# Reordering the expert stage of a mixer and product-key expert layer: dot s+1 ahead of diagonal s, later routing, queries between steps

## The chip, the cores and the metric

The kernel runs as one program on 8 cores of one Trainium2 chip. Each core computes 64 of the 512 tokens. The metric is the device time in microseconds of the slowest core; smaller is better. Times are medians over runs.

## The reference

One layer: four token mixers side by side (pooling, chunked attention, sliding-window attention, spatial gating), an output projection, a layer norm, and then a feed-forward part made of experts that are looked up by product keys, with a second layer norm. The change touches only the lookup part, cut here to what matters:

```python
def peer_ffn(x, w_q, sub_keys, expert_u, expert_v):
    q = (xt @ w_q).reshape(n_tok, PEER_HEADS, 2, D_SUBKEY)                  # 8 heads
    sc = jnp.einsum('thzd,hznd->thzn', q, sub_keys)
    top_v, top_i = lax.top_k(sc, PEER_TOPK)                                 # 16 of 128, twice
    cand_s = top_v[:, :, 0, :, None] + top_v[:, :, 1, None, :]              # 256 sums
    best_s, pos = lax.top_k(cand_s, PEER_TOPK)                              # 16 of 256
    e_idx = jnp.take_along_axis(cand_i, pos, axis=-1)                       # of 16384 experts
    gate = jax.nn.softmax(best_s, axis=-1)
    hidden = jnp.einsum('pd,pkd->pk', xb, expert_u[idx])
    act = jax.nn.gelu(hidden, approximate=False)
    return jnp.einsum('pk,pkd->pd', g * act, expert_v[idx])
```

Each token has 8 heads x 16 experts, and each expert is a row of U and a row of V of 1024 float32 numbers each.

## The kernel before, in words

All engines run programs written out by hand, ordered by semaphores. A core's 64 tokens with two heads fill the 128 partitions, so a "pair" hp (0 to 3) is two heads, and a pair has 16 "steps" s, one expert per partition and step: 64 steps in all.

After the mixers and the first norm, the expert stage runs as follows.

- TensorE makes for each pair the queries (`q`, line 621: 16 matmuls, each recorded twice in the trace), their transposition (`qT`, 629) and the key scores (`sc`, 639). ScalarE evacuates `q` and `qT` from PSUM (708). The order of these jobs among the first steps on TensorE is the table `ROUTING`.
- VectorE's `route(hp)` (1009 to 1044 and 983 to 993) takes the top 16 keys of both halves and the top 16 sums. It writes the numbers of the first eight experts halfway (`experts_at`, first call), then the gate input (1042), then the numbers of the other eight. `gates(hp)` (1049, 1050) normalizes the gates once ScalarE has made the exponential (783).
- GpSimd (POOL) issues for each step one indirect DMA (1160): 128 rows of 8 KB, U and V of one expert for each partition, into slot s % 8 of a ring of `RING` = 8 slots in `w_place`. Gather s waits until step s - 8 is multiplied (`y_done`), and every eighth one until its experts are known. The last two steps are split: first the U rows of steps 62 and 63, then V of 62, then V of 63 in two parts.
- For each step VectorE makes `dot(s)` (1058): U rows times x, summed to `hidden`; ScalarE makes the gelu (789); VectorE makes `weigh(s)` (1068), the diagonal matrix of gate times activation, in one of `DIAGS` = 4 buffers; TensorE multiplies it with the V rows (660, eight records a step) and accumulates y in PSUM.
- Near the end TensorE runs matmuls on an identity whose results nobody reads, to keep its clock up (680): three ahead of the wait of each of steps 58 to 62, and five more behind step 62's wait for its diagonal.
- Behind the last step come the statistics (1089, 1091), the exchange between the halves, the second norm, and the store.

On VectorE the order before is: `route(0)`, `gates(0)`, then for each pair dot and diagonal of its first `AHEAD` = 4 steps, `route` of the next pair, the other 12 steps, and `gates` of the next pair.

The first eight slots fill while route(0) still runs: the weights for the queries, the keys and everything else loaded by the sync queue are in SBUF by then.

Of the kernel before, what the change touches and what calls it, by code (L numbers as in the profile page):

```python
# [65 lines left out]
def offsets(fields):  # L66
    at, where = 0, {}
    for name, width in fields:
# [15 lines left out]
AHEAD = 4  # L84
# [4 lines left out]
ROUTING = (("q", 0), ("qT", 0), ("sc", 0), ("x1", 0), ("x1", 1), ("ln2", 0), ("ln2", 1), ("y", -1), ("q", 1), ("q", 2), ("q", 3), ("y", 0), ("y", 1), ("qT", 1), ("sc", 1), ("y", 2),  # L89
           ("qT", 2), ("sc", 2), ("y", 3), ("qT", 3), ("sc", 3))  # L90
# [53 lines left out]
def layer_program(nc, early_in, late_in, rows_ln2_in, x_rolled, w_in, w_out, wq, keys, experts, out):  # L144
    with ExitStack() as ctx:
# [181 lines left out]
        def bank(name):  # L327
            return psum[:, JOB_AT[name] % BANKS, :]
# [67 lines left out]
        def _(pe):  # L396
# [285 lines left out]
            for s in range(AHEAD, STEPS):  # L682
# [22 lines left out]
        def _(act):  # L705
# [80 lines left out]
            def gelus(hp, ks):  # L786
                for s in range(hp * TOPK + ks.start, hp * TOPK + ks.stop):
                    act.wait_ge(dot_done, s + 1)
                    nc.scalar.activation(active[:, s:s + 1], hidden[:, s:s + 1], ACT.Gelu).then_inc(gelu_done, 1)  # L789
# [5 lines left out]
            for i in range(2):  # L795
                evac(("ln2", i), ln2_sb[:, i, :], bank(("ln2", i)))
            queries(1)
            gate_exponentials(0)
            gelus(0, slice(0, 1))
            queries(2)  # L800
            gelus(0, slice(1, 2))
            queries(3)
            transposed_queries(1)
            gelus(0, slice(2, 3))
            transposed_queries(2)
            gelus(0, slice(3, AHEAD))
            transposed_queries(3)
            gate_exponentials(1)
            gelus(0, slice(AHEAD, TOPK))
            for hp in range(1, PAIRS - 1):  # L810
                gelus(hp, slice(0, AHEAD))
                gate_exponentials(hp + 1)
                gelus(hp, slice(AHEAD, TOPK))
            gelus(PAIRS - 1, slice(0, TOPK))
# [6 lines left out]
        def _(dve):  # L821
# [250 lines left out]
            def experts_of(hp, ks):  # L1072
                for s in range(hp * TOPK + ks.start, hp * TOPK + ks.stop):
                    dot(s)
                    weigh(s)

            route(0)
            gates(0)
            evacuated(dve, ("x1", 1))
            for hp in range(PAIRS - 1):  # L1080
                experts_of(hp, slice(0, AHEAD))
                route(hp + 1)
                experts_of(hp, slice(AHEAD, TOPK))
                gates(hp + 1)
            experts_of(PAIRS - 1, slice(0, TOPK))


# [197 lines left out]
```

## Time and profile before

| what | value |
|---|---|
| median of 3 runs | 300.9 us (300.04 to 302.24) |
| profiled execution | 301.37 us |
| span of its slowest core (core 5) | 299.6 us |
| spans of the eight cores | 297.5 to 299.6 us |
| mean granted TensorE clock, by core | 0.739 to 0.768 |
| bytes moved by the profiled core | 93.20 MB, 311 GB/s over the span |
| dots (line 1058), 64 | 78.3 us busy, 1223 ns each |
| diagonals (line 1068), 64 | 27.6 us busy, 432 ns each |
| weighted rows (line 660), 512 records | 104.0 us busy |

The span runs from the first to the last instruction of a core; what the execution has more lies around it. In the profile PE is TensorE's matmul side and PEld its weight loads, DVE is VectorE, ACT is ScalarE, POOL is GpSimd. In the page's slices each digit is a busy share in tenths. A window row gives the stretch, its length, the busy time of PE, PEld, DVE, ACT and POOL with the number of instructions, then the granted clock, the mean busy share of the 16 DMA engines, and GB/s. A timeline row gives start, duration, engine, line and operation, and in brackets how long the engine was idle ahead of it and what ended that.

### The profile page before, as it was taken

The numbers are of one execution on the slowest core, as the hardware profiler recorded it, in microseconds if no ns is written. First come the engines' busy times: TensorE is split into PE (matmuls) and PEld (weight loads), VectorE is DVE, ScalarE is ACT, GpSimd is POOL, SyncE is SP. The second block draws the span as 40 slices with busy tenths as digits, with TensorE's granted clock in tenths as the row PEclk, the third lists the DMA queues.
The fourth block names the chain that finished last, engine by engine and source line by source line (L and its number), as shares of the span: only waits on it lengthen the run. The fifth ranks groups of instructions, "written<-read, shape, count | busy, mean of one in ns | idle before, by whom it ended". The sixth has DMA issues, their size and how long they took to land.

```text
span 299.6 us, 3270 instructions; the slowest of 8 cores (297.5 to 299.6 us)
## 1 busy us (share of the span) xinstructions
PE 210.2 (70%) x1193; PEld 119.9 (40%) x1193; DVE 170.2 (57%) x465; ACT 52.7 (18%) x146; POOL 86.6 (29%) x90
## 2 busy tenths in 40 slices
PE   8799999998796982575562485576085645756882
PEld 8686548676553750222220231232032312323551
DVE  3780102722193549886569876447986564464563
ACT  2341102830130513110011210002210000000011
POOL 2000302200045031287331174423046343235200
PEclk9999999999997586588555577555558565555798
DMA  6999999996969999699999999999999999999971
GB/s 164 315 362 322 348 357 339 318 339 221 302 206 273 335 337 343 235 308 306 330 340 346 341 343 345 335 336 336 352 307 324 357 329 336 334 349 342 337 259 35
DMA packets 12435, 93.20 MB, mean 311 GB/s; under 512 B 1538, under 2 KB 1538, under 8 KB 3076
## 3 DMA queue, kind: packets, MB, share of 16 engines
q0 software_dynamic: 9520, 67.11, 66.5%
q1 hardware_dynamic: 2820, 25.76, 26.1%
q8 instruction: 9, 0.15, 0.2%
q10 hardware_dynamic: 80, 0.13, 0.1%
q14 instruction: 6, 0.05, 0.0%
HBM read 92.73 MB, written 0.26 MB: 310 GB/s over the span
## 4 chain that ended last, share of the span: by engine, by line
DMA 41%; PE 38%; DVE 9%; issue 6%; POOL 2%; ACT 2%; SPq 1%; ACTq 0%
DMA w_place<-in_experts,expert 38%; PE psum L660 7%; PE psum L621 6%; PE psum L434 6%; PE psum L441 6%; DMA w_place<-in_w_in 3%; PE psum L577 2%; POOL w_place L1160 2%; PE psum L488 2%; DVE diag L1068 1%; PE psum L465 1%; PE psum L596 1%; PE psum L680 1%; SPq L347 1%; ACT active L789 1%
## 5 line engine op out<-in xcount | busy, mean ns | idle before, releaser
L660 PE MATMUL psum<-w_place,diag 128*64 128x256 f32 x512 | 104.0, 552 | 73.3 <-DVE diag L1068 72.4
L1160 POOL DMA_INDIRECT w_place<-in_experts,expert x67 | 78.3, 1169 | 146.0 <-PE psum L660 106.8
L1058 DVE SCALAR_TENSOR_TENSOR o_place<-w_place,x 128x1024 f32<-128x1024 f32 x64 | 78.3, 1223 | 39.2 <-DMA w_place<-in_experts,expert 39.1
L660 PEld LDWEIGHTS psum<-w_place,diag 128*64 128x64 f32 x512 | 43.9, 189 | 130.4 <-DVE diag L1068 109.2
L1068 DVE TENSOR_SCALAR diag<-ident,active,gate 128x64 f32<-128x64 f32 x64 | 27.6, 432 | 20.9 <-ACT active L789 20.6
L789 ACT ACTIVATE active<-hidden 128x1 f32<-128x1 f32 x64 | 13.1, 204 | 142.6 <-DVE o_place L1058 140.2
L621 PE MATMUL psum<-q_place,o_place 128*64 128x256 f32 x128 | 19.1, 445 | 3.6 <-issue 3.2
L434 PE MATMUL psum<-w_place,x_place 128*128 128x256 f32 (+1 forms) x80 | 20.3, 406 | 1.8 <-DMA w_place<-in_w_in 1.4
L441 PE MATMUL psum<-x_place,w_place 128*128 128x128 f32 (+2 forms) x80 | 18.0, 382 | 0.0
L434 PEld LDWEIGHTS psum<-w_place,x_place 128*128 128x128 f32 x80 | 14.8, 190 | 6.5 <-DMA w_place<-in_w_in 2.0
L621 PEld LDWEIGHTS psum<-q_place,o_place 128*64 128x64 f32 x128 | 12.8, 159 | 9.5 <-issue 5.3
L441 PEld LDWEIGHTS psum<-x_place,w_place 128*128 128x128 f32 x80 | 11.4, 191 | 5.9 <-issue 3.9
L874 DVE TENSOR_SCALAR x_place<-psum,early 128x128 f32<-128x128 f32 x16 | 5.4, 396 | 8.2 <-PE psum L417 8.2
L1125 POOL TENSOR_TENSOR q_place<-q_place 128x640 f32<-128x640 f32 x1 | 1.3, 1252 | 29.8 <-DMA q_place<-in_late 29.8
L708 ACT ACTIVATE o_place<-psum 128x256 f32<-128x256 f32 (+1 forms) x11 | 4.6, 422 | 26.8 <-remote 12.1
L719 ACT ACTIVATE x_place<-psum,early 128x128 f32<-128x128 f32 x16 | 6.1, 461 | 12.1 <-PE psum L417 12.1
L577 PE MATMUL psum<-o_place,mixT 128*64 128x512 f32 x32 | 7.3, 594 | 0.0
L447 PE MATMUL psum<-x_place 128*128 128x128 f32 x42 | 6.3, 323 | 1.1 <-DVE x_place L878 1.1
L680 PE MATMUL psum<-ident 128*128 128x128 f32 x40 | 6.8, 314 | 0.0
L447 PEld LDWEIGHTS psum<-x_place 128*128 128x128 f32 x42 | 6.1, 237 | 1.1 <-DVE x_place L878 1.1
L680 PEld LDWEIGHTS psum<-ident 128*128 128x128 f32 x40 | 5.5, 211 | 2.5 <-issue 2.3
L1049 DVE RECIPROCAL gate_sum<-gate_sum 128x1 f32<-128x1 f32 x4 | 1.1, 282 | 7.8 <-ACT gate L783 7.8
(160 smaller groups left out, 172.5 us busy)
## 6 DMA issues: line engine op xcount, KB each, us to landing
q_place<-in_wq SPq DMA_DIRECT2D x4, 2048.0 KB, 47.4
o_place<-in_w_out SPq DMA_DIRECT2D x1, 4096.0 KB, 45.2
w_place<-in_w_in SPq DMA_DIRECT2D x1, 3072.0 KB, 23.1
w_place<-in_w_in SPq DMA_DIRECT2D x2, 1536.0 KB, 32.1
q_place<-in_x_rolled SPq DMA_DIRECT2D x3, 512.0 KB, 10.0
q_place<-in_late SPq DMA_DIRECT2D x1, 1447.5 KB, 26.1
w_place<-in_experts,expert POOLq DMA_INDIRECT x67, 16.4
w_place<-in_w_in SPq DMA_DIRECT2D x2, 512.0 KB, 7.5
```

Of the source, the lines that this page charges most:

```text
L434: last = nc.tensor.matmul(ps[:, 0:width], xT[:, c, tb * P:(tb + 1) * P], w_view(weights)[:, c, :], start=(c == 0), stop=(c == DC - 1))
L441: last = nc.tensor.matmul(ps, w_view(weights)[:, c, chunk * P:(chunk + 1) * P], xT[:, c, tokens], start=(c == 0), stop=(c == DC - 1))
L447: nc.tensor.matmul(psum[:, BANKS + 1, 0:WARM_COLUMNS], zeros[:, 0:P], zeros, start=True, stop=True)
L577: nc.tensor.matmul(ps[CHUNK * half:CHUNK * (half + 1), :], mixT[:, c, :], w_out_sb[:, c, half * 512:(half + 1) * 512], start=(c == 0), sto ...
L621: last = nc.tensor.matmul(ps[CHUNK * half:CHUNK * (half + 1), 0:2 * P], x1T[:, c, :], wq_sb[:, hp, c, half, :], start=(c == 0), stop=(c == ...
L660: last = nc.tensor.matmul(y_halves[CHUNK * half:CHUNK * (half + 1), i, :], diag[:, s % DIAGS, :], ring[:, s % RING, at:at + 256], start=Fa ...
L680: nc.tensor.matmul(bank(("ln2", 1))[:, 0:P], ident, ident, start=True, stop=True)
L719: nc.scalar.activation(xT[:, c, tb * P:(tb + 1) * P], bank(("xT", tb, 0))[:, c * P:(c + 1) * P], ACT.Identity, bias=ln_in_bT[:, c:c + 1], ...
L789: nc.scalar.activation(active[:, s:s + 1], hidden[:, s:s + 1], ACT.Gelu).then_inc(gelu_done, 1)
L1058: nc.vector.scalar_tensor_tensor(out=products[:, s % 2, :], in0=ring[:, s % RING, 0:D], scalar=1.0, in1=x1[:, :], op0=ALU.mult, op1=ALU.mu ...
L1068: nc.vector.tensor_scalar(diag[:, s % DIAGS, :], ident2, active[:, s:s + 1], gate[:, s // TOPK, s % TOPK:s % TOPK + 1], ALU.mult, ALU.mult)\
L1160: return nc.gpsimd.indirect_dma_start(out=out, out_offset=None, in_=experts, element_offset=first, in_offset=bass.IndirectOffsetOnAxis(ap= ...
```

## The change

ScalarE's order is written anew: the gate exponential of pair 0 stands right behind the evacuations of x1 and of the norm's rows, ahead of queries 1, and gelus are split around the evacuations of queries and transposed queries at steps 6, 9, 18, 21, 34 and 37. The exponentials of pairs 1 to 3 stand behind gelu 12, 24 and 40.

VectorE makes dot s+1 before diagonal s throughout, the first dot ahead of `gates(0)`. `route(1)` comes behind step 11's diagonal, `route(2)` behind step 23's, `route(3)` behind step 39's (`ROUTE_AFTER`).

TensorE's table places queries, transposition and scores of pair 1 behind steps 4, 7 and 9, those of pair 2 behind steps 16, 19 and 21, those of pair 3 behind steps 32, 35 and 37. The loads, the gathers, the ring, the end of TensorE's program and the arithmetic stay.

```diff
-AHEAD = 4
+ROUTE_AFTER = (12, 8, 8)
...
-ROUTING = (("q", 0), ("qT", 0), ("sc", 0), ("x1", 0), ("x1", 1), ("ln2", 0), ("ln2", 1), ("y", -1), ("q", 1), ("q", 2), ("q", 3), ("y", 0), ("y", 1), ("qT", 1), ("sc", 1), ("y", 2),
...
+           *steps_of(0, 5), ("q", 1), *steps_of(5, 8), ("qT", 1), *steps_of(8, 10), ("sc", 1),
...
-            for s in range(AHEAD, STEPS):
+            for s in range(FIRST_STEPS, STEPS):
...
+            gate_exponentials(0)
+            gelus(0, 6)
             queries(1)
-            gate_exponentials(0)
-            gelus(0, slice(0, 1))
+            gelus(6, 9)
+            transposed_queries(1)
+            gelus(9, ROUTE_AFTER[0] + 1)
+            gate_exponentials(1)
+            gelus(ROUTE_AFTER[0] + 1, 18)
             queries(2)
...
             route(0)
+            evacuated(dve, ("x1", 1))
+            dot(0)
             gates(0)
-            evacuated(dve, ("x1", 1))
-            for hp in range(PAIRS - 1):
-                experts_of(hp, slice(0, AHEAD))
-                route(hp + 1)
-                experts_of(hp, slice(AHEAD, TOPK))
-                gates(hp + 1)
-            experts_of(PAIRS - 1, slice(0, TOPK))
-
+            for s in range(STEPS):
+                hp, k = divmod(s, TOPK)
+                if s + 1 < STEPS:
+                    dot(s + 1)
+                weigh(s)
+                if hp + 1 < PAIRS:
+                    if k == ROUTE_AFTER[hp] - 1:
+                        route(hp + 1)
+                    if k == TOPK - 1:
+                        gates(hp + 1)
```

VectorE around the start of route(1) before: the last two of the four steps ahead of it (1058 is a dot, 1068 a diagonal, 1009 the route's first instruction).

```order
L1058 SCALAR_TENSOR_TENSOR o_place,hidden<-w_place,x 128x1024 [waits gathered2]
L1068 TENSOR_SCALAR diag<-ident,active,gate 128x64 [waits gelu_done]
L1058 SCALAR_TENSOR_TENSOR o_place,hidden<-w_place,x 128x1024 [waits gathered3]
L1068 TENSOR_SCALAR diag<-ident,active,gate 128x64 [waits gelu_done]
L1009 MAX top_v<-psum 128x8 [waits pe_job]
```

And after the change, around the start of the same route (1067 is a dot, 1077 a diagonal, 1018 the route's first instruction):

```order
L1067 SCALAR_TENSOR_TENSOR o_place,hidden<-w_place,x 128x1024 [waits gathered3]
L1077 TENSOR_SCALAR diag<-ident,active,gate 128x64 [waits y_done,gelu_done]
L1067 SCALAR_TENSOR_TENSOR o_place,hidden<-w_place,x 128x1024 [waits gathered4]
L1077 TENSOR_SCALAR diag<-ident,active,gate 128x64 [waits y_done,gelu_done]
L1018 MAX top_v<-psum 128x8 [waits pe_job]
```

Before the change four diagonals lie ahead of route(1); now twelve do, and the dot of the next step stands ahead of each diagonal.

ScalarE from the evacuation of x1 on, before (708 evacuates, 783 is the gate exponential, 789 a gelu):

```order
L708 ACTIVATE x<-psum 128x512 [waits pe_job] x2
L708 ACTIVATE o_place<-psum 128x512 [waits pe_job] x2
L708 ACTIVATE o_place<-psum 128x256 [waits pe_job]
L783 ACT_TABLE_LOAD
L783 ACTIVATE gate,gate_sum<-gate 128x16 [waits gate_in]
L789 ACT_TABLE_LOAD
L789 ACTIVATE active<-hidden 128x1 [waits dot_done]
L708 ACTIVATE o_place<-psum 128x256 [waits pe_job]
```

And after the change (715, 790 and 796 in their place):

```order
L715 ACTIVATE x<-psum 128x512 [waits pe_job] x2
L715 ACTIVATE o_place<-psum 128x512 [waits pe_job] x2
L790 ACT_TABLE_LOAD
L790 ACTIVATE gate,gate_sum<-gate 128x16 [waits gate_in]
L796 ACT_TABLE_LOAD
L796 ACTIVATE active<-hidden 128x1 [waits dot_done] x6
L715 ACTIVATE o_place<-psum 128x256 [waits pe_job]
L796 ACTIVATE active<-hidden 128x1 [waits dot_done] x3
```

The exponential moved ahead of the evacuation of queries 1, and that evacuation behind six gelus.

VectorE at the end of the program, before:

```order
L1058 SCALAR_TENSOR_TENSOR o_place,hidden<-w_place,x 128x1024 [waits gathered5]
L1068 TENSOR_SCALAR diag<-ident,active,gate 128x64 [waits y_done,gelu_done]
L1058 SCALAR_TENSOR_TENSOR o_place,hidden<-w_place,x 128x1024 [waits u_gathered0]
L1068 TENSOR_SCALAR diag<-ident,active,gate 128x64 [waits y_done,gelu_done]
L1058 SCALAR_TENSOR_TENSOR o_place,hidden<-w_place,x 128x1024 [waits u_gathered1]
L1068 TENSOR_SCALAR diag<-ident,active,gate 128x64 [waits y_done,gelu_done]
```

And after the change:

```order
L1067 SCALAR_TENSOR_TENSOR o_place,hidden<-w_place,x 128x1024 [waits u_gathered0]
L1077 TENSOR_SCALAR diag<-ident,active,gate 128x64 [waits y_done,gelu_done]
L1067 SCALAR_TENSOR_TENSOR o_place,hidden<-w_place,x 128x1024 [waits u_gathered1]
L1077 TENSOR_SCALAR diag<-ident,active,gate 128x64 [waits y_done,gelu_done] x2
L1097 BN_STATS stats<-psum 128x6 [waits y_half_done]
```

Here u_gathered0 and u_gathered1 are the U rows of steps 62 and 63. The last dot stood between the last two diagonals; now both of these follow it.

## Rows read from the trace of the kernel before

**Rows 1.** The page: busy time, and DMA share and rate in 40 slices.

```profile
PE 210.2 (70%) x1193; PEld 119.9 (40%) x1193; DVE 170.2 (57%) x465; ACT 52.7 (18%) x146; POOL 86.6 (29%) x90
...
DMA  6999999996969999699999999999999999999971
GB/s 164 315 362 322 348 357 339 318 339 221 302 206 273 335 337 343 235 308 306 330 340 346 341 343 345 335 336 336 352 307 324 357 329 336 334 349 342 337 259 35
```

**Rows 2.** The page's DMA queues: packets, MB, share of 16 engines.

```profile
q0 software_dynamic: 9520, 67.11, 66.5%
```

**Rows 3.** Windows of core 5.

```profile
122.50:125.00 2.50, 2.15 (x10) 1.06 (x12) 2.23 (x5) 0.20 (x1) 0.00 (x0) 0.50 0.89 328
125.00:127.50 2.50, 2.50 (x14) 1.09 (x12) 2.11 (x5) 0.28 (x2) 2.02 (x2) 0.57 0.05 20
127.50:130.00 2.50, 1.74 (x14) 0.55 (x10) 2.07 (x5) 0.33 (x2) 2.15 (x2) 0.81 0.93 318
130.00:140.00 10.00, 7.67 (x48) 3.25 (x48) 7.49 (x16) 1.02 (x5) 8.09 (x6) 0.81 1.00 309
140.00:220.00 80.00, 40.81 (x186) 16.54 (x188) 56.25 (x167) 10.66 (x32) 26.59 (x23) 0.56 0.99 339
```

**Rows 4.** Waits of core 5: us in total, times, longest.

```profile
DVE o_place L1058 <- DMA w_place<-in_experts,expert: 39.1, 36, 1.9
```

**Rows 5.** Windows of core 2.

```profile
125.00:130.00 5.00, 2.74 (x18) 1.09 (x16) 3.68 (x7) 0.41 (x2) 3.89 (x4) 0.81 1.01 344
...
140.00:285.00 145.00, 86.51 (x400) 36.52 (x398) 93.55 (x235) 15.08 (x54) 52.61 (x45) 0.57 0.99 336
```

**Rows 6.** Span and mean granted clock by core.

```profile
core 2: 299.2 us, clock 0.739
...
core 5: 299.6 us, clock 0.742
```

**Rows 7.** Timeline of POOL on core 5: gathers 8, 11 and 12.

```profile
106.79 0.94 POOL L1160 DMA_INDIRECT w_place<-in_experts,expert  x1 [11.70 <-PE psum L660]
...
112.98 0.94 POOL L1160 DMA_INDIRECT w_place<-in_experts,expert  x1 [1.92 <-PE psum L660]
125.11 1.36 POOL L1160 DMA_INDIRECT w_place<-in_experts,expert  x1 [11.19 <-PE psum L660]
```

**Rows 8.** Timeline of core 5 at the end of the steps.

```profile
289.58 0.31 DVE L1068 TENSOR_SCALAR diag<-ident,active,gate 128x64 f32<-128x64 f32 x1 [0.27 <-ACT active L789]
289.81 1.22 DVE L1058 SCALAR_TENSOR_TENSOR o_place<-w_place,x 128x1024 f32<-128x1024 f32 x1
289.95 1.19 PEld L680 LDWEIGHTS psum<-ident 128*128 128x128 f32 x10 [0.23 <-DVE diag L1068]
...
291.26 1.95 PE L660 MATMUL psum<-w_place,diag 128*64 128x256 f32 x16
...
291.31 0.31 DVE L1068 TENSOR_SCALAR diag<-ident,active,gate 128x64 f32<-128x64 f32 x1 [0.27 <-ACT active L789]
292.83 0.43 DVE L1089 BATCH_NORM_STATS2 stats<-psum 128x6 f32<-128x256 f32 x1 [1.21 <-PE psum L660]
```

**Rows 9.** Timeline of VectorE on core 5: end of route(0), then the gates.

```profile
92.35 0.17 DVE L993 SCALAR_TENSOR_TENSOR expert<-key_of 128x8 uint32<-128x8 f32 x1
100.28 0.16 DVE L1049 RECIPROCAL gate_sum<-gate_sum 128x1 f32<-128x1 f32 x1 [7.75 <-ACT gate L783]
```

**Rows 10.** Timeline of TensorE on core 5: end of the queries.

```profile
98.12 6.84 PE L621 MATMUL psum<-q_place,o_place 128*64 128x256 f32 x36 [0.48 <-issue]
```

**Rows 11.** Timeline of core 5: a route, one step's matmuls, two dots.

```profile
157.06 0.49 DVE L1009 MAX8 top_v<-psum 128x8 f32<-128x128 f32 x2
157.20 1.98 PE L660 MATMUL psum<-w_place,diag 128*64 128x256 f32 x8 [0.75 <-DVE diag L1068]
...
160.67 0.17 DVE L993 SCALAR_TENSOR_TENSOR expert<-key_of 128x8 uint32<-128x8 f32 x1
...
166.72 1.23 DVE L1058 SCALAR_TENSOR_TENSOR o_place<-w_place,x 128x1024 f32<-128x1024 f32 x1
...
168.46 1.22 DVE L1058 SCALAR_TENSOR_TENSOR o_place<-w_place,x 128x1024 f32<-128x1024 f32 x1
```

More of the change, by code:

```diff
@@ L79, with steps_of @@
 BANKS = 6
-AHEAD = 4
+ROUTE_AFTER = (12, 8, 8)
 HALF_K = TOPK // 2
-ROUTING = (("q", 0), ("qT", 0), ("sc", 0), ("x1", 0), ("x1", 1), ("ln2", 0), ("ln2", 1), ("y", -1), ("q", 1), ("q", 2), ("q", 3), ("y", 0), ("y", 1), ("qT", 1), ("sc", 1), ("y", 2),
-           ("qT", 2), ("sc", 2), ("y", 3), ("qT", 3), ("sc", 3))
+def steps_of(first, end):
+    return tuple(("y", s) for s in range(first, end))
+ROUTING = (("q", 0), ("qT", 0), ("sc", 0), ("x1", 0), ("x1", 1), ("ln2", 0), ("ln2", 1), ("y", -1),
+           *steps_of(0, 5), ("q", 1), *steps_of(5, 8), ("qT", 1), *steps_of(8, 10), ("sc", 1),
+           *steps_of(10, 17), ("q", 2), *steps_of(17, 20), ("qT", 2), *steps_of(20, 22), ("sc", 2),
+           *steps_of(22, 33), ("q", 3), *steps_of(33, 36), ("qT", 3), *steps_of(36, 38), ("sc", 3))
+FIRST_STEPS = 38
 def psum_jobs():
@@ L784, in gate_exponentials, with gelus @@
                     .then_inc(gate_exp, 1)
-            def gelus(hp, ks):
-                for s in range(hp * TOPK + ks.start, hp * TOPK + ks.stop):
+            def gelus(first, end):
+                for s in range(first, end):
                     act.wait_ge(dot_done, s + 1)
@@ L796, in _ @@
                 evac(("ln2", i), ln2_sb[:, i, :], bank(("ln2", i)))
+            gate_exponentials(0)
+            gelus(0, 6)
             queries(1)
-            gate_exponentials(0)
-            gelus(0, slice(0, 1))
-            queries(2)
-            gelus(0, slice(1, 2))
+            gelus(6, 9)
[3 more added lines that the diff above has]
+            gelus(ROUTE_AFTER[0] + 1, 18)
+            queries(2)
+            gelus(18, 21)
+            transposed_queries(2)
+            gelus(21, TOPK + ROUTE_AFTER[1] + 1)
+            gate_exponentials(2)
+            gelus(TOPK + ROUTE_AFTER[1] + 1, 34)
             queries(3)
[L803 to L806, printed above, removed]
+            gelus(34, 37)
             transposed_queries(3)
[L808 to L814, printed above, removed]
+            gelus(37, 2 * TOPK + ROUTE_AFTER[2] + 1)
+            gate_exponentials(3)
+            gelus(2 * TOPK + ROUTE_AFTER[2] + 1, STEPS)
             ln_std(LN_2)
@@ L1070, in weigh @@
                     .then_inc(diag_done, 1)
[L1072 to L1075, printed above, removed]
             route(0)
+            evacuated(dve, ("x1", 1))
+            dot(0)
             gates(0)
-            evacuated(dve, ("x1", 1))
-            for hp in range(PAIRS - 1):
-                experts_of(hp, slice(0, AHEAD))
-                route(hp + 1)
-                experts_of(hp, slice(AHEAD, TOPK))
-                gates(hp + 1)
-            experts_of(PAIRS - 1, slice(0, TOPK))
+            for s in range(STEPS):
[8 more added lines that the diff above has]
+                        gates(hp + 1)
             dve.wait_ge(y_half_done, 1)
```

## The prediction

> **What bounds the kernel now.** I read the page first: TensorE is busy for 70% of the span, VectorE for 57%, ScalarE for 18%, but the 16 DMA engines are at nine tenths or more in nearly every slice up to 288 us, near 340 GB/s [rows 1]. Of 93 MB moved, 67 MB is queue 0, the expert gathers [rows 2]: 64 gathers of 128 rows of 8 KB, 1.05 MB each. At the 339 GB/s of 140 to 220 us [rows 3] one gather takes 1.05 / 0.339 = 3.1 us. That is the beat of the expert stage. VectorE spends 39.1 us in 36 waits before a dot for a gather [rows 4].
>
> So I looked for holes in the DMA share, core by core. Core 5, the profiled one and the slowest, has one: a share of 0.05 in 125 to 127.5 us, 0.89 before it and 0.93 after it, so 0.3 + 2.4 + 0.2 = 2.8 us of idle engines with the edges, or 2.4 alone [rows 3]. Core 2 has none: 1.01 in 125 to 130 us and 0.99 from 140 to 285 us [rows 5]. Yet core 5 ends only 0.4 us after core 2 [rows 6]. Closing the hole of core 5 therefore moves the slowest core by 0.4 us, not by 2.8.
>
> The hole's origin: gather 11 is issued at 112.98 and gather 12 not before 125.11 [rows 7], because its slot is freed by step 4, and step 4 stands behind route(1) on VectorE.
>
> At the end the chain is: the U rows of the last steps, dot 63, diagonal 63, matmuls, norm. Diagonal 62 is written at 289.58; five warm-up matmuls (ten records) load their weights from 289.95 on; behind them come the rows of steps 62 and 63 at 291.26, and the statistics at 292.83 [rows 8].
>
> **The change part by part.** The work is the same: 64 dots, 64 diagonals, four routes, 3 jobs on TensorE for each pair, 67 gathers. Only the order moves.
>
> *Gate exponential first on ScalarE.* It stood behind the evacuation of queries 1. Core 5's VectorE idled 7.75 us for it: route(0) ended at 92.5, the reciprocal of the gate sum came at 100.28, and dot 0 behind it [rows 9]. Dot 0 now needs only its gather and route(0). That brings the first slots forward, gather 8 from 106.79 [rows 7] by several us. Nothing is bought directly: gathers 0 to 7 are 8 x 3.1 = 25 us of transfer from 87 us on, so the queues are full to about 111 either way. What it buys is depth.
>
> *Queries 1 to 3 between later steps.* A queries job is 32 records; at 36 records in 6.84 us [rows 10] it takes 6.1 us at a low clock. It now stands inside the step stream, once per pair, with ScalarE parked on its evacuation: gelu 6, 18 and 34 queue behind it, and behind them diagonals 6, 18 and 34, and the slots they free. Per pair TensorE needs 16 x 2.0 us for the steps at the low clock [rows 11], 6.1, and an estimated 1.3 for the two short jobs: 39.4 of 16 x 3.1 = 49.6 us, so it catches up. What hides the job is the five or six gathers then in flight. Cost 0; if scores 1 are late for route(1), the wait is added to the hole below.
>
> *Route(1) after 12 steps instead of 4.* This removes the hole of core 5: steps 4 to 11 no longer wait for the route. What is late next is route(1) itself: gather 16 needs the first eight experts of pair 1, which were known long before, and now come last. From the start of dot 12: dot 12 and diagonal 11, 1.22 + 0.25 = 1.5; the route's first half, 157.06 to 160.84 in pair 1's place, 3.8 [rows 11]; to POOL's issue 0.3; from an issue to full engines, 125.11 to about 127.7, 2.6 [rows 3, 7]. Sum 8.2 us. Queued at that moment are gathers 13, 14, 15 = 9.3 us. Engines that run dry ahead of the slowest take up to 1 us of it (0.3 us lie idle ahead of the hole in rows 3). Margin 0.1 to 0.8 us; with gathers at 357 GB/s, the best slice of rows 1, three take 8.8 and the margin is down to -0.4. Bounds of this term: 0 from below, since a later issue cannot speed a full queue, and 1.5 us from above. I take 0.3 on every core.
>
> The Trainium skill (DMA: Bandwidth & Descriptors, section Latency and other measured facts) gives about 1 us from a GpSimd issue to the first byte. The trace has 2.6 us to busy engines [rows 3, 7]. By the page's figure the margin would be 1.6 us larger and this term 0.
>
> *Dot s+1 ahead of diagonal s.* It hides ScalarE's gelu: with data present a step took 1.74 us, dot to dot, 166.72 to 168.46 [rows 11], and now takes 1.5. Worth nothing while a gather takes 3.1. In exchange every slot is freed one gather later: seven in flight instead of eight. Then routes 2 and 3, from the visible landing of gather 24: dot and diagonal 1.5, route 9.7, dot 25 and diagonal 24 1.5, matmuls 2.0 [rows 11], issue 0.3, restart 2.6: 17.6 us, against seven gathers, 21.7 us, less 1 for the spread. Margin 3.1 us. Cost 0; with TensorE at the low clock and scores 2 up to 3 us late, the margin is 0.
>
> At the end it costs. Diagonal 62 now waits for dot 63, which can't begin much before the 289.81 of [rows 8], since diagonal 61 and dot 62 stand before it as well. So diagonal 62 is written at 289.81 + 1.25 = 291.1 instead of 289.58, the five warm-ups go from 289.95 to about 291.4, and everything behind them moves by the same 1.5 us: rows of 62 at 292.8, statistics at 294.3. Diagonal 63 is no later than before (291.3), but it is no longer last. A second way gives the same: the rows of step 61 and the three warm-ups ahead of the wait for diagonal 62 now also stand behind dot 62, and end near 291.5. Bounds: 2.4 from above (all sixteen warm-up records in a row behind dot 63); from below 0, if they run inside the wait after all. I take 1.5, because the order of TensorE's rows gives it directly; and every core has this tail.
>
> *Sum*, against the profiled execution of 301.37 us, whose slowest span is 299.6, with 1.8 us around it: the slowest core without the hole is core 2 at 299.2 [rows 6]; + 1.5 (tail) + 0.3 (route 1) = 301.0; core 5 would be at 299.6 - 2.8 + 1.8 = 298.6. 301.0 + 1.8 = 302.8. The profiled execution lies 0.5 above the median of the runs, 300.9, so for a median I predict **302.3 us**, 0.5% slower. A measurement of this kernel tells about 1% from no change, 3 us: 297.9 to 303.9.
>
> **The rivals.**
> *Tail hidden (0.25).* The warm-ups fall into waits, or the U rows of step 63 come early enough; then only the 0.4 us of core 5's hole counts: 299.2 + 0.3 + 1.8 - 0.5 = 300.8. For it: dot 63 began right behind diagonal 62, so its data may have been there before [rows 8]. Against: five warm-ups stand behind the wait for diagonal 62 in TensorE's program.
> *Starved hand-over, slower (0.18).* Place: the slots of gathers 16, 25 and 32. Mechanism: the next pair's experts are known only when three gathers are left, and queries on a slow TensorE push scores 1, or a slot, past that. At the clock of 0.56 that core 5 has in 140 to 220 us [rows 3], near the lower level of 1.2 GHz, queries 1 take 6 us and diagonal 6 waits for them. It decides once route(1)'s experts come over 1.1 us late, or route(2) over 3 us late. Price 1 to 3 us: at 2.5, 304.8. Against: the granted clock is 0.81 in 127.5 to 140 us, where matmuls follow closely [rows 3].
> *Faster through fuller queues (0.10).* After the hole core 5 moved 309 GB/s for 10 us at a share of 1.00 [rows 3], as if thinly filled queues ran slower; at 339 it would save 0.9 us. If deeper queues also mended the slices of 302 and 273 GB/s in 75 to 97 us [rows 1], some 1.6 us more: 302.3 - 2.5 = 299.8. Only with the tail hidden as well is it over 1% faster. Against: the early slices lie before any slot is reused.
>
> **How the numbers follow.** Forecast 0.47, tail hidden 0.25, starved 0.18, faster 0.10. The forecast's own range is 301.3 to 303.5. The range 299.8 to 305.2 takes in the hidden tail, most of the starved case and the edge of the fuller queues. Over 1% slower: three quarters of the starved case and a little of the forecast, 0.16. Over 1% faster: 0.04. Within: 0.80.
>
> **What would show it.** The DMA share of core 5 at 125 us back at 0.99; a dip between 135 and 140 us of under 1 us; gather 16 issued within 1 us of the first experts of route(1). The last but one diagonal written after the last dot, ten warm-up records behind it, and the statistics some 3.3 us after the last dot's end instead of 1.9. Wrong would be: the transfers of the stage ending more than 1 us away from where they end now (then the stage was not at its beat), or the statistics following the last dot as before.

## The result, and the profile after

The changed kernel takes 303.09 us (median of 10 runs) against 300.25 us for the kernel before on the same chip: a ratio of 1.0092, 95% interval 1.0067 to 1.0116. One of the ten runs took 315.4 us, with a lower granted clock on half of the cores; the ratio leaves it out. The change is 2.8 us slower where 1.4 were predicted (302.3 from 300.9). The profiled execution took 304.05 us; its slowest core, 7, has a span of 302.3 us.

Two lines of the page after (slices of 7.56 us) answer to [rows 1]:

```profile
DMA  6999999995979999997999999999999999999951
GB/s 169 316 364 327 334 371 327 331 346 143 294 224 273 324 334 338 321 365 260 292 323 341 350 339 345 326 321 335 324 340 334 353 320 335 343 346 333 330 205 35
```

The reader is to see one new weak place: slices 19 and 20 (136 to 151 us) carry 260 and 292 GB/s. Further on the beat is the old one. VectorE now waits longer for gathers (us in total, times, longest; compare [rows 4]) and nothing is gained by it: it is done with its other work sooner and stands at the same beat.

```profile
DVE o_place L1067 <- DMA w_place<-in_experts,expert: 73.0, 47, 3.1
```

The old hole is gone. Windows of core 5 after (stretch, length, busy time and count of PE, PEld, DVE, ACT, POOL, then granted clock, DMA share, GB/s), against the 0.05 of [rows 3]:

```profile
122.50:125.00 2.50, 1.90 (x8) 0.72 (x8) 1.42 (x3) 0.16 (x1) 0.00 (x0) 0.53 1.00 354
125.00:127.50 2.50, 2.41 (x15) 1.65 (x16) 0.87 (x2) 0.05 (x1) 0.00 (x0) 0.50 1.00 344
```

In its place stands one at the hand-over to pair 1. Windows of core 7 after:

```profile
130.00:135.00 5.00, 3.90 (x16) 1.54 (x16) 3.41 (x15) 1.60 (x3) 0.00 (x0) 0.50 0.97 370
135.00:137.50 2.50, 0.05 (x2) 0.00 (x0) 2.23 (x13) 0.00 (x0) 0.55 (x1) 0.50 0.96 334
137.50:140.00 2.50, 0.00 (x0) 0.00 (x0) 2.36 (x15) 0.00 (x0) 1.96 (x3) 0.50 0.45 187
140.00:142.50 2.50, 0.00 (x0) 0.00 (x0) 2.29 (x10) 1.59 (x3) 1.24 (x2) 0.50 0.88 262
...
145.00:150.00 5.00, 5.00 (x30) 2.73 (x26) 4.46 (x12) 0.61 (x3) 2.46 (x3) 0.59 0.97 287
```

The share tells 0.55 x 2.5 + 0.12 x 2.5 = 1.7 us of idle engines from 137.5 to 142.5 us, and later 287 GB/s at a share of 0.97. That the low rate comes from the thin queues isn't shown: from 145 to 150 us core 3, which had hardly a hole, moved only 275 GB/s at a share of 1.00. The timeline of core 7 (start, length, engine, line, operation; in brackets the idle time before and what ended it) has the path that the prediction summed:

```profile
131.56 1.23 DVE L1067 SCALAR_TENSOR_TENSOR o_place<-w_place,x 128x1024 f32<-128x1024 f32 x1 [1.45 <-DMA w_place<-in_experts,expert]
...
136.51 0.17 DVE L1002 SCALAR_TENSOR_TENSOR expert<-key_of 128x8 uint32<-128x8 f32 x1
...
136.95 0.94 POOL L1168 DMA_INDIRECT w_place<-in_experts,expert  x1 [13.97 <-DVE expert L1002]
```

From dot 12 to the issue 5.4 us pass, as forecast (5.6), and they do on all eight cores. The two terms around it were off on this core, and the reader finds them in one-microsecond windows of core 7 after:

```profile
137.00:138.00 1.00, 0.00 (x0) 0.00 (x0) 0.93 (x7) 0.00 (x0) 0.89 (x1) 0.50 0.91 336
138.00:139.00 1.00, 0.00 (x0) 0.00 (x0) 0.96 (x8) 0.00 (x0) 0.84 (x1) 0.50 0.57 238
139.00:140.00 1.00, 0.00 (x0) 0.00 (x0) 0.93 (x7) 0.00 (x0) 0.73 (x2) 0.50 0.08 33
140.00:141.00 1.00, 0.00 (x0) 0.00 (x0) 0.91 (x6) 0.65 (x3) 0.73 (x2) 0.50 0.89 188
```

The engines are busy again at 140.0, 3.1 us after the issue and not 2.6; and the queued gathers ran out between 138 and 139, on most engines some 7 us after dot 12 and not 9.3.

Core 7 is the worst of eight. By the packet records of queue 0, from the issue of gather 16 to its first packet it took 1.8 to 3.1 us, 2.6 in the mean, which is the forecast's figure; and from the start of dot 12 to the last completion of gather 15 it took 8.0 to 9.1 us, 8.5 in the mean. By the windows of 135 to 140 us the engines stood idle for 1.2 to 1.5 us on cores 2, 4 and 7 and for 0.2 to 0.4 us on the other five. Cores 7 and 2 are also the two with the longest spans (302.3 and 301.9 us).

The end of core 7 after answers to [rows 8]. Dots are L1067, diagonals L1077, warm-ups L687, steps' rows L667:

```profile
290.42 0.31 DVE L1077 TENSOR_SCALAR diag<-ident,active,gate 128x64 f32<-128x64 f32 x1
...
290.76 1.23 DVE L1067 SCALAR_TENSOR_TENSOR o_place<-w_place,x 128x1024 f32<-128x1024 f32 x1
290.98 0.63 PEld L667 LDWEIGHTS psum<-w_place,diag 128*64 128x64 f32 x8
...
291.92 0.67 DVE L1077 TENSOR_SCALAR diag<-ident,active,gate 128x64 f32<-128x64 f32 x2
...
292.00 2.05 PE L687 MATMUL psum<-ident 128*128 128x128 f32 x16
...
293.98 1.95 PE L667 MATMUL psum<-w_place,diag 128*64 128x256 f32 x16
295.54 0.43 DVE L1097 BATCH_NORM_STATS2 stats<-psum 128x6 f32<-128x256 f32 x1 [2.96 <-PE psum L667]
```

Diagonals 62 and 63 are written together behind dot 63 (x2); all sixteen warm-up records (six ahead of the wait for diagonal 62, ten behind it) then run in one go. From the start of the last dot to the first statistics it is 4.8 us here; in [rows 8] it was 3.0.

A ledger of all cores. The completion records of queue 0 say when each gather had landed; these are means over the eight cores, of one profiled execution each, worked out from those records (us between the landings of two gathers; gather 66 is the last V part; "end" is the last instruction):

```
kernel                      11>15  15>18  18>24  24>66  66>end  end, mean core
before                       13.3    9.5   18.5  122.3    7.6   298.3
after                        12.1   11.1   18.9  121.6    9.2   300.2
route(1) after 11 steps      12.3    9.3   18.7  122.0    9.0   298.5
route(1) after 13 steps      12.0   13.7   19.2  120.7    9.1   301.8
last dot ahead, in before    13.3    9.2   18.4  121.7    9.3   299.1
old end                      12.0   11.4   18.5  121.2    7.7   298.1
old end, route(1) after 8    12.4    9.3   18.8  122.2    7.6   297.2
```

Of after against before: -1.2 where core 5 (16.7 to 12.2 us) and, less, core 4 lose their hole; +2.0 from gather 15 to 24, the hand-over; +1.6 behind the last transfer; -0.7 come back in the long stretch. The transfers themselves end 0.4 us later on the mean core. The slowest core suffers more than the mean one, since the new hole is uneven: from gather 15 to 18 it took 9.5 us on core 0, 12.8 on core 7.

### The profile page after: what moved, and what is told of

It reads as the page before. It is cut to its first block, busy times and chain, and to the rows that moved or that the text cites. A ratio compares the mean times of both kernels' runs of the same rounds, so it can differ in the third digit from the quotient of the medians.

```text
span 302.3 us, 3270 instructions; the slowest of 8 cores (298.6 to 302.3 us)
## 1 busy us (share of the span) xinstructions
PE 211.0 (70%) x1193; PEld 122.0 (40%) x1193; DVE 162.3 (54%) x465; ACT 52.3 (17%) x146; POOL 89.0 (29%) x90
## 4 chain that ended last, share of the span: by engine, by line
DMA 48%; PE 30%; DVE 10%; issue 7%; POOL 3%; ACT 1%; SPq 1%; DVEq 0%; POOLq 0%
DMA w_place<-in_experts,expert 45%; PE psum L667 7%; PE psum L441 6%; PE psum L448 6%; DMA w_place<-in_w_in 3%; POOL w_place L1168 3%; PE psum L584 2%; PE psum L495 2%; PE psum L628 1%; PE psum L687 1%; PE psum L472 1%; PE psum L603 1%; DVE diag L1077 1%; SPq L354 1%; DVE top_i L1021 1%
## 5 line engine op out<-in xcount | busy, mean ns | idle before, releaser
L667 PE MATMUL psum<-w_place,diag 128*64 128x256 f32 x512 | 103.5, 557 | 80.2 <-DVE diag L1077 80.1
L1168 POOL DMA_INDIRECT w_place<-in_experts,expert x67 | 80.7, 1204 | 147.6 <-PE psum L667 94.7
L1067 DVE SCALAR_TENSOR_TENSOR o_place<-w_place,x 128x1024 f32<-128x1024 f32 x64 | 78.3, 1224 | 73.1 <-DMA w_place<-in_experts,expert 73.0
L667 PEld LDWEIGHTS psum<-w_place,diag 128*64 128x64 f32 x512 | 45.0, 192 | 133.4 <-DVE diag L1077 110.4
L1077 DVE TENSOR_SCALAR diag<-ident,active,gate 128x64 f32<-128x64 f32 x64 | 19.8, 310 | 3.2 <-ACT active L796 3.1
L628 PEld LDWEIGHTS psum<-q_place,o_place 128*64 128x64 f32 x128 | 11.7, 172 | 7.7 <-issue 4.2
L687 PEld LDWEIGHTS psum<-ident 128*128 128x128 f32 x40 | 5.5, 212 | 2.7 <-issue 2.7
L687 PE MATMUL psum<-ident 128*128 128x128 f32 x40 | 6.5, 312 | 0.0
L719 ACT ACTIVATE std<-mean_var,eps 128x1 f32<-128x1 f32 x7 | 2.1, 298 | 19.6 <-DVE mean_var L852 15.7
```

The source lines that it names most:

```text
L628: last = nc.tensor.matmul(ps[CHUNK * half:CHUNK * (half + 1), 0:2 * P], x1T[:, c, :], wq_sb[:, hp, c, half, :], start=(c == 0), stop=(c == ...
L667: last = nc.tensor.matmul(y_halves[CHUNK * half:CHUNK * (half + 1), i, :], diag[:, s % DIAGS, :], ring[:, s % RING, at:at + 256], start=Fa ...
L687: nc.tensor.matmul(bank(("ln2", 1))[:, 0:P], ident, ident, start=True, stop=True)
L1067: nc.vector.scalar_tensor_tensor(out=products[:, s % 2, :], in0=ring[:, s % RING, 0:D], scalar=1.0, in1=x1[:, :], op0=ALU.mult, op1=ALU.mu ...
L1077: nc.vector.tensor_scalar(diag[:, s % DIAGS, :], ident2, active[:, s:s + 1], gate[:, s // TOPK, s % TOPK:s % TOPK + 1], ALU.mult, ALU.mult)\
L1168: return nc.gpsimd.indirect_dma_start(out=out, out_offset=None, in_=experts, element_offset=first, in_offset=bass.IndirectOffsetOnAxis(ap= ...
```

## The experiments

Theory: two causes, the hand-over at route(1) and the end, both from the dot that goes ahead and from the 12 steps; queries, routes 2 and 3 and seven gathers in flight cost nothing. Rivals: only the end; only the hand-over; the queries that stand between the steps. Every run was timed against the kernel before on its own chip. The chips differ (before at 304.5 us for the first four runs, 300.2 or 300.5 for the others), so ratios are compared, not times. Edits are of the changed kernel unless the text says otherwise. "Last dot to statistics" is the time from the start of dot 63 to the first statistics, the mean over eight timelines: 2.95 us before, 4.59 after.

### e1: route(1) after 8 steps

```diff
-ROUTE_AFTER = (12, 8, 8)
+ROUTE_AFTER = (8, 8, 8)
-           *steps_of(0, 5), ("q", 1), *steps_of(5, 8), ("qT", 1), *steps_of(8, 10), ("sc", 1),
-           *steps_of(10, 17), ("q", 2), ...
+           *steps_of(0, 1), ("q", 1), *steps_of(1, 4), ("qT", 1), *steps_of(4, 6), ("sc", 1),
+           *steps_of(6, 17), ("q", 2), ...
```

ScalarE's order follows (queries 1 behind gelu 1, the transposed ones behind gelu 4).

> The changed kernel, with route(1) behind 8 steps instead of 12 and the queries, transposition and scores of pair 1 behind steps 0, 3 and 5 (as pairs 2 and 3 have them). Theory A: of the 2.8 us that the change costs, some 2 us are the hand-over at route(1) (three gathers left in the queues when the experts of gather 16 are known) and some 1.6 us the end, less the hole of core 5. Then this run is at 301.0 to 301.8 us, the DMA share of 135 to 140 us is 0.98 or more on all cores, and gather 16 lands 3.1 us behind gather 15. Rival B: the loss comes from seven instead of eight gathers in flight and from queries between steps, all along. Then it stays at 302.8 to 303.4 us.

Measured: 1.0049 (1.0032 to 1.0067). From gather 15 to 18 it took 9.6 us, on a chip that is 1.4% slower. The hand-over is worth about 0.4%, though the queries of pair 1 moved as well; e8 and e9 take that apart. The rest of the loss stays, and so does the end (4.55 us).

### e2: dot 63 alone behind diagonal 62

```diff
-                if s + 1 < STEPS:
+                if s + 1 < STEPS - 1:
                     dot(s + 1)
                 weigh(s)
+                if s + 1 == STEPS - 1:
+                    dot(s + 1)
```

> The changed kernel, with dot 63 behind diagonal 62 as before; dots 1 to 62 still stand one ahead. Theory A: statistics begin 3.0 us after the start of dot 63 instead of 4.4 to 4.9, the last gather lands where it did, and the run is at 301.3 to 301.8 us. Rival C: the end is bounded by the landing of the last V rows, and the later statistics are only what the hole of the hand-over leaves; then 302.8 to 303.3 us.

Measured: 1.0081 (1.0054 to 1.0109), and 4.49 us from the last dot to the statistics, where 3.0 were expected. This edit gives back nothing that can be told. Core 0 (4.34 us) shows why:

```profile
291.24 1.23 DVE L1067 SCALAR_TENSOR_TENSOR o_place<-w_place,x 128x1024 f32<-128x1024 f32 x1 [0.60 <-DMA w_place<-in_experts,expert]
...
292.39 0.67 DVE L1077 TENSOR_SCALAR diag<-ident,active,gate 128x64 f32<-128x64 f32 x2
...
292.75 1.08 PE L667 MATMUL psum<-w_place,diag 128*64 128x256 f32 x8
292.97 1.22 DVE L1067 SCALAR_TENSOR_TENSOR o_place<-w_place,x 128x1024 f32<-128x1024 f32 x1
293.76 2.05 PE L687 MATMUL psum<-ident 128*128 128x128 f32 x16
...
295.75 1.95 PE L667 MATMUL psum<-w_place,diag 128*64 128x256 f32 x16
```

Diagonal 62 is now early (292.39), but diagonal 61 was written in the same moment, since it still stands behind dot 62. Step 61's rows come at 292.75 and the sixteen warm-up records behind them. That is the prediction's "second way", and it holds the end up by itself: seven cores take 4.2 to 4.5 us. Core 5, the slowest, takes 6.1, since its granted clock was at the lower level just there:

```profile
292.00:293.00 1.00, 1.00 (x7) 0.24 (x3) 1.00 (x3) 0.07 (x1) 0.00 (x0) 0.50 0.75 303
```

### e3: both of these

The two edits above together.

> Both edits of the two kernels ahead of it in one. Theory A: the two costs add, so 299.3 to 300.2 us, at or a little below the kernel before (300.3), since the hole of core 5 is gone too. Rival B (depth and queries): 301.5 us or more.

Measured: 1.0045 (1.0027 to 1.0063), 4.48 us at the end. The expectation failed: by the ratio this is 301.6 us from 300.25, inside the band named for rival B. It is the same as e1, as it must be if e2's edit does nothing; e4, e10 and e11 have to decide against rival B.

### e4: no dot ahead at all

```diff
-                if s + 1 < STEPS:
-                    dot(s + 1)
+                if s > 0:
+                    dot(s)
                 weigh(s)
```

ScalarE's gate exponentials 1 to 3 come one gelu earlier.

> The changed kernel with each dot right ahead of its own diagonal from step 1 on; route(1) still behind step 11, but now before dot 12 and so one gather earlier. The exponentials of pairs 1 to 3 stand one gelu earlier. Theory A: the end is as before (3.0 us from the last dot to the statistics), and at route(1) four gathers are queued instead of three, so the hole is gone: 299.5 to 300.4 us. Rival B with the queries as the cause: 302 us or more. If only the end comes back and the hole stays: 301.5 us.

Measured: 1.0005 (0.9983 to 1.0027). Both costs vanish, with queries and routes left where the change put them: 3.00 us at the end, and 9.7 us from gather 15 to 18, since route(1) starts from the landing of gather 11 and not of 12, with one gather more still queued. The end of core 3:

```profile
292.10 2.24 PE L687 MATMUL psum<-ident 128*128 128x128 f32 x16
...
292.58 0.32 DVE L1077 TENSOR_SCALAR diag<-ident,active,gate 128x64 f32<-128x64 f32 x1 [0.27 <-ACT active L796]
292.85 1.23 DVE L1067 SCALAR_TENSOR_TENSOR o_place<-w_place,x 128x1024 f32<-128x1024 f32 x1
...
294.26 1.95 PE L667 MATMUL psum<-w_place,diag 128*64 128x256 f32 x16
...
295.83 0.43 DVE L1097 BATCH_NORM_STATS2 stats<-psum 128x6 f32<-128x256 f32 x1 [1.16 <-PE psum L667]
```

The sixteen warm-up records begin before the last dot and run beside it. VectorE's stall of 0.27 us for each gelu is back, and costs nothing. The dot ahead bought nothing, then, and with the routes where the change has them both costs need it.

### e5 and e8: route(1) after 13 steps, and after 11

```diff
-ROUTE_AFTER = (12, 8, 8)
+ROUTE_AFTER = (13, 8, 8)
```

> The changed kernel with route(1) behind 13 steps instead of 12: one gather fewer is queued when the experts of gather 16 become known. Theory A: the hole grows by one gather, 3.1 us, on every core, gather 16 lands 7 to 8 us behind gather 15, and the ratio is 1.018 to 1.021. Rival: if the hand-over is hidden by something else it stays at 1.009.

Measured: 1.0182 (1.0161 to 1.0204), 13.7 us from gather 15 to 18. The ratio is as expected; gather 16 lands 6.1 us behind gather 15 in the mean (4.5 to 7.5 by core), where 7 to 8 were expected on every core. Core 2 issues gather 16 at 140.25, with its queue just empty:

```profile
139.00:140.00 1.00, 0.00 (x0) 0.00 (x0) 0.88 (x4) 0.00 (x0) 0.00 (x0) 0.50 0.10 41
140.00:141.00 1.00, 0.00 (x0) 0.00 (x0) 0.95 (x6) 0.00 (x0) 0.75 (x1) 0.50 0.00 0
...
142.00:143.00 1.00, 0.00 (x0) 0.00 (x0) 0.93 (x5) 0.00 (x0) 0.69 (x2) 0.50 0.00 0
143.00:144.00 1.00, 0.00 (x0) 0.00 (x0) 0.93 (x6) 0.57 (x3) 0.69 (x2) 0.50 0.71 139
```

Nothing moves for 3.0 us behind the issue, though POOL issued two more gathers meanwhile (at 141.49 and 142.73). Core 7 of the same execution also has empty engines when it issues, and is back after 1.6 us (first packet at 140.51):

```profile
138.88 0.94 POOL L1168 DMA_INDIRECT w_place<-in_experts,expert  x1 [16.57 <-DVE expert L1002]
```

```profile
139.00:140.00 1.00, 0.00 (x0) 0.00 (x0) 0.93 (x7) 0.00 (x0) 0.82 (x1) 0.50 0.00 0
140.00:141.00 1.00, 0.00 (x0) 0.00 (x0) 0.96 (x9) 0.00 (x0) 0.91 (x1) 0.50 0.75 131
```

By the packet records it is 1.6 us on cores 1, 3, 5 and 7, and 2.2 to 3.0 us on cores 0, 2, 4 and 6. The restart is no constant, and what sets it stays open.

> The changed kernel with route(1) behind 11 steps instead of 12: four gathers queued at the hand-over instead of three. Theory A2: 13 steps cost one gather more than 12, and 11 leave the queues full, so the share of 135 to 140 us is 0.98 and only the end remains, ratio 1.004 to 1.006. If the hand-over were a fixed cost of a late route, it would stay at 1.008 to 1.009.

e8 has 11 in the same place. Measured: 1.0062 (1.0043 to 1.0081), 9.3 us from gather 15 to 18, no hole. The window of its core 2 that covers the old hole:

```profile
135.00:140.00 5.00, 0.00 (x0) 0.00 (x0) 4.66 (x18) 1.59 (x3) 1.55 (x2) 0.50 1.00 346
```

With 8 steps at 1.0049 (e1), the response to 8, 11, 12 and 13 steps is 0.5, 0.6, 0.9 and 1.8%: flat, then a corner, then 2.7 us for a step, nearly the 3.1 of a gather.

### e6: the last dot ahead, in the kernel before

```diff
-            experts_of(PAIRS - 1, slice(0, TOPK))
+            experts_of(PAIRS - 1, slice(0, TOPK - 2))
+            dot(STEPS - 2)
+            dot(STEPS - 1)
+            weigh(STEPS - 2)
+            weigh(STEPS - 1)
```

> The kernel before, with one pair swapped: dot 63 ahead of diagonal 62. Nothing else moves. Theory A2: diagonal 62 is late by 1.4 us, the five warm-ups behind it start late by as much, ratio 1.004 to 1.005, and 4.2 to 4.5 us from the start of dot 63 to the statistics. If the warm-ups were hidden in the wait for the last V rows, 1.000.

Measured: 1.0083 (1.0061 to 1.0104), which is 2.5 us from one dot; the medians, 302.34 against 300.23 us, give 2.1. More than the 1.004 to 1.005 expected. Six cores take 4.39 us from last dot to statistics, 1.4 more than before, as worked out; cores 2 and 5 take 5.90 and 5.96, and these two end last (spans 300.2 and 300.3 us, the others 297.8 to 299.7). Core 2:

```profile
288.58 0.67 DVE L1068 TENSOR_SCALAR diag<-ident,active,gate 128x64 f32<-128x64 f32 x2
...
288.94 1.59 PE L680 MATMUL psum<-ident 128*128 128x128 f32 x10 [2.17 <-DVE diag L1068]
...
290.46 3.38 PE L660 MATMUL psum<-w_place,diag 128*64 128x256 f32 x16
...
293.33 0.43 DVE L1092 BATCH_NORM_STATS2 stats<-psum 128x6 f32<-128x256 f32 x1 [4.09 <-PE psum L660]
```

and its windows (the granted clock stands third from the end):

```profile
288.00:290.00 2.00, 1.06 (x9) 1.06 (x10) 1.20 (x4) 1.29 (x2) 0.00 (x0) 1.00 0.15 61
290.00:292.00 2.00, 2.00 (x11) 1.20 (x12) 0.00 (x0) 0.20 (x1) 0.00 (x0) 0.50 0.00 0
```

TensorE stood idle for 2.17 us for diagonal 62, and the granted clock is 0.50 from 290 us on (1.2 GHz, the lower of its two levels): the last sixteen rows take 3.38 us. Core 0, where the idle time before the warm-ups was 1.00 us:

```profile
290.12 1.38 PE L680 MATMUL psum<-ident 128*128 128x128 f32 x10 [1.00 <-DVE diag L1068]
291.43 1.95 PE L660 MATMUL psum<-w_place,diag 128*64 128x256 f32 x16
```

The same rows take 1.95. The warm-ups exist to hold the clock in this wait; behind it they are pure delay, and on two cores the clock is gone as well (core 5 had idled 2.38 us). The length of that one idle stretch doesn't decide it: core 7 idled as long and kept its clock at 1.00.

```profile
289.43 1.38 PE L680 MATMUL psum<-ident 128*128 128x128 f32 x10 [2.37 <-DVE diag L1068]
290.74 1.95 PE L660 MATMUL psum<-w_place,diag 128*64 128x256 f32 x16
```

### e10: the old order from dot 57 on

```diff
-                if s + 1 < STEPS:
+                if s + 1 <= STEPS - WARM_STEPS - 2:
                     dot(s + 1)
                 weigh(s)
+                if STEPS - WARM_STEPS - 2 < s + 1 < STEPS:
+                    dot(s + 1)
```

> The changed kernel, with each dot from 57 on behind the diagonal of the step ahead of it, as before; dots 1 to 56 one ahead. Moving dot 63 alone gave nothing back: step 61's rows and the three warm-ups behind them, late by dot 62, then set the end. Theory A2: with all steps that have warm-ups in the old order the statistics come 3.0 us after the start of dot 63, and the ratio to the kernel before falls from 1.009 to 1.004 (1.4 us). If it stays at 1.008 or above, the end isn't what the order of the last dots costs.

Measured: 1.0025 (1.0008 to 1.0042), 3.01 us at the end: the old value. Against the changed kernel the whole end is worth 0.67%, 2.0 us, give or take 0.9 by the two intervals. e2 had put one dot back; with all the dots that stand beside warm-ups put back, nothing is late. Core 7 has the old picture: the warm-ups begin ahead of dot 63, and the rows of steps 62 and 63 follow 1.8 us behind its start:

```profile
286.34 2.15 PE L687 MATMUL psum<-ident 128*128 128x128 f32 x16
...
286.97 1.22 DVE L1067 SCALAR_TENSOR_TENSOR o_place<-w_place,x 128x1024 f32<-128x1024 f32 x1
...
288.77 1.95 PE L667 MATMUL psum<-w_place,diag 128*64 128x256 f32 x16 [0.28 <-DMA w_place<-in_experts,expert]
```

### e11: the old end and route(1) after 8 steps

e10's edit and e1's.

> The same end, and route(1) behind 8 steps. Theory A2: both costs are gone, ratio 0.998 to 1.001, with dots one ahead and queries between steps as in the change. Rival B (seven gathers in flight, queries between steps) leaves 1.003 or more.

Measured: 0.9991 (0.9978 to 1.0004). Nothing is left of the loss. What remains of the change (exponential first, queries between the steps, dot ahead up to step 56, seven gathers in flight, no hole on core 5) is worth 0.3 us of 300, not to be told from none. Between e10 and e11 on one chip lies the hand-over at 12 steps (with the place of pair 1's queries, which e9 finds to be worth nothing): 0.34%, 1.0 us by the ratios, 1.6 us by the medians (301.18 and 299.62). This version is 1% better than the changed kernel, not clearly better than the one before.

### e9: the queries where they were

TensorE's jobs of pairs 1 to 3 and ScalarE's evacuations go back to the places that the kernel before gives them; exponential, routes and dots as changed.

```diff
-           *steps_of(0, 5), ("q", 1), *steps_of(5, 8), ("qT", 1), ...
-FIRST_STEPS = 38
+           ("q", 1), ("q", 2), ("q", 3), ("y", 0), ("y", 1), ("qT", 1), ("sc", 1), ("y", 2),
+           ("qT", 2), ("sc", 2), ("y", 3), ("qT", 3), ("sc", 3))
+FIRST_STEPS = 4
```

> The changed kernel with TensorE's queries 1 to 3, transpositions and scores where they were before the change (queries ahead of step 0, the rest by step 3), and ScalarE's evacuations with them; the exponential of pair 0 still first, dots one ahead, route(1) behind 12 steps. Theory: where these jobs stand costs nothing either way, ratio 1.008 to 1.010. If queries between steps are part of the loss, 1.004 to 1.007.

Measured: 1.0100 (1.0078 to 1.0123), as the changed kernel. The rival of the queries falls: their place is worth nothing that can be measured, on either side.

### e7: the exponential first, alone, in the kernel before

```diff
-            queries(1)
             gate_exponentials(0)
+            queries(1)
```

> The kernel before, with only the exponential of pair 0 ahead of the evacuation of queries 1. Theory: step 0 comes earlier on the cores whose queries are late, so the hole at 125 us (core 5 of the profiled execution) closes there, and the others don't move, since their queues are full: ratio 0.998 to 1.000. If the time of steps 0 to 3 isn't what opens the hole, exactly 1.000 with the hole still there.

Measured: 1.0006 (0.9990 to 1.0022). On core 5 of this execution the hole is gone, with route(1) still after four steps:

```profile
125.00:127.50 2.50, 1.86 (x16) 0.95 (x16) 2.23 (x5) 0.20 (x1) 1.67 (x3) 0.96 0.96 334
```

The time doesn't show it; the prediction had priced the hole at 0.4 us of the slowest core. Whether the exponential's place mended it is open: the queries' evacuation on that core also came 5 us earlier here (93.12 instead of 98.17 us) than in the execution of before, and that delay changes from one execution to another.

### e12: no warm-ups behind the wait for diagonal 62

```diff
-WARM_LAST_WAIT = 5
+WARM_LAST_WAIT = 0
```

> The changed kernel without the five warm-up matmuls behind the wait for diagonal 62 (results that nobody reads). Theory A2: they stand on the path there, so the statistics come 3.1 to 3.4 us after the start of dot 63 instead of 4.4 to 4.7 and the ratio is 1.004 to 1.006, as long as the granted clock stays at 1.00 for the last two steps. If it falls to 0.5 there, the rows of the two steps take 3.4 instead of 2.0 us and all is lost again: 1.008 or more.

Left out are five matmuls whose result nobody reads. Measured: 1.0068 (1.0041 to 1.0094); 3.48 us at the end in place of 4.59. The six cores with a granted clock of 1.00 there take 3.3 us in the mean, as expected; cores 6 and 7 have a clock of 0.81, their last sixteen rows take 2.33 us instead of 1.95, and core 7, the slowest, takes 4.40 in all. Ten of the sixteen records were then 1.3 of the 1.6 us; the rest is the second way, through the rows of step 61. The gain in the ratio, 0.24%, is not clear of the changed kernel's by the intervals, and the lower clock on two cores may hide part of it; the timelines are clear.

## Why the prediction held in direction and missed in size

The time lies in the forecast's own range, 301.3 to 303.5 us, but the loss is twice the one forecast, and that the range held is owed to its width: one of its terms was off by a factor of three or more.

*The old hole is worth 0.4 us.* Not contradicted, and not to be told from nothing. The mean core gained 1.2 us there, the slowest core nothing to speak of: e11, where only this gain is left, lies 0.3 us below before (interval 0.7 below to 0.1 above), and e7 at +0.2.

*The end, +1.5 us: right cause, and right in size for the mean core.* Both ways of the prediction exist, and each was shown alone: diagonal 62 behind dot 63 (e6), the rows of step 61 behind dot 62 (e2); e12 splits the first. The mean core pays 1.6 us in the timelines. By the runs the end costs 2.0 us (e10, give or take 0.9), which isn't clear of 1.6, and in e6 2.1 to 2.5 us where 1.4 was worked out. In e6 the records show what comes on top: on cores 2 and 5 the granted clock was 0.50 in the warm-ups or the last rows, and these two ended last. Core 5 of e2 shows the same loss with the dots ahead. In the profiled execution of the changed kernel itself no core had it (the last rows took 1.95 us on all eight), so how often it strikes there is not shown. The prediction moved the warm-ups in time and never asked what the now unguarded wait does to the clock.

*The hand-over, +0.3 us: this is the term that failed.* Measured: 1.0 us by the ratios (e10 less e11; 1.6 by their medians), 0.9 and 1.3 by the ratios of e8 and e1 against the changed kernel's, and 2.0 us in the landings from gather 15 to 24 on the mean core, part of which comes back later. The path of VectorE and POOL was right to 0.2 us on every core. What was wrong stands on both sides of it. "Three gathers = 9.3 us" was 8.5 us in the mean and 8.0 on core 7 by the last completion (dot 12 began after gather 12 had landed, and 130 to 135 us ran at 370 GB/s there), with most engines out of work about 1 us sooner still. "2.6 us from an issue to full engines" was right in the mean of the changed kernel, but it was taken as one number for every core: it was 1.8 us on core 5 and 3.1 on cores 4 and 7. Margin of core 7 by these numbers: 8.0 - 1.0 - 5.4 - 3.1 = -1.5 us, where the prediction had 0.1 to 0.8. So "0.3 on every core" became 0.2 to 0.4 us on five cores and 1.2 to 1.5 on three, and the metric is the slowest core. The prediction had named the ingredients (357 GB/s, up to 1 us of unevenness; the best slice of rows 1 is 362, an early one) and taken the middle. A margin of tenths on a sum of four estimates is no margin. The chance of the starved rival was put at 0.18 with a price of 1 to 3 us; the price came true at its lower edge, at route(1) only, but not its mechanism: the issue followed dot 12 by 5.4 us on every core, so scores 1 were never late, and e9 finds the queries' place to be worth nothing.

The Trainium skill (DMA: Bandwidth & Descriptors, section Latency and other measured facts) gives about 1 us to the first byte from a GpSimd issue. By that the last sum would be +0.6 and there would be no hole. The traces don't agree: they have 3.1 us to the first packet on core 7 of the changed kernel, whose engines ran empty meanwhile, and 1.6 to 3.0 us in e5, for an indirect gather of 1 MB.

*Nothing for queries, routes 2 and 3, seven in flight.* Shown: e9 for the queries, e11 for the rest together; the stretch from gather 24 to 66 is in no kernel of the ledger longer than before.

*Dot ahead worth nothing.* Shown by e4: without it the change costs 0.05% (interval -0.17 to +0.27).

*Fuller queues faster.* Not borne out: e11 has no hole and the earlier first slots, and the whole of it is 0.3 us below before (0.7 at the edge of its interval), not the 2.5 of that rival.

*The signs named ahead.* The share at 125 us is 1.00, gather 16 is issued 0.4 us after the experts' operation begins, diagonal 62 comes after the last dot, the transfers end 0.4 us away. The statistics follow the last dot's end by 3.6 us on core 7 and by 3.4 in the mean, where 3.3 were forecast. The dip at 135 to 140 us, forecast under 1 us, was 0.2 to 0.4 on five cores but 1.2 to 1.5 on cores 2, 4 and 7; it is the sign that showed the miss.

Open: why 0.7 to 1.6 us come back from gather 24 to 66 in the kernels with a hole (0.6 do in e6, which has none); what makes the restart 1.6 us on one core and 3.0 on another; what delays the queries on some cores between 93 and 98 us in some executions. None was tried.

## What to carry to other kernels

Where a ring of transfers is refilled by indices that are computed late, count the latest point in time, not in steps: path to the issue, plus the *longest* restart measured on empty engines, against the queued transfers at their *fastest* rate less the spread of the engines; one step beyond the corner costs nearly a whole transfer (8, 11, 12, 13 steps: 0.5, 0.6, 0.9, 1.8%). Work that fills a wait (warm-up matmuls) is free only while it stands inside the wait: when an order changes, look first at what is queued behind the moved release, on every path to it. And a reordering that only lets an engine wait earlier at the same beat buys nothing; VectorE's waits for gathers grew to 73 us here.

## What the runs showed of the hardware that was not expected

An indirect gather issued to empty queues moved nothing for 3.0 us, with two more issued meanwhile (e5, core 2); on core 7 of the same execution the first packet came after 1.6 us, and before's [rows 3, 7] had suggested 2.6 for all. From 145 to 150 us after the change core 7 moved 287 GB/s at a share of 0.97, and core 3 275 at 1.00, where the stage's rate is 339: a full share is not a full rate. And in e6 idle stretches of TensorE of 2.17 us on core 2 and 2.38 us on core 5, at a granted clock of 1.00, were followed by 0.50, while 2.37 us on core 7 and 1.00 us on core 0 left the clock and the last rows (1.95 us) as they were; on core 2 these took 3.38. A reordering by 1.4 us took the clock from two cores of eight and not from the others.
